# Issuing the key pages of a paged cache from ScalarE instead of GpSimd

## The edit

ScalarE issues the 64 key pages too, on the queue that carries the value pages, one chunk after the chunk in which VectorE uses the slot; the wait for the slot is the same. The first two pages are issued at chunk 19 (FIRST - 5). GpSimd keeps the queries, the states and the stores. The load of the next query stays at the chunk of the last key page of a sequence.

```diff
@@ in the ScalarE program @@
+            def load_key(n):
+                if n >= 2:
+                    act.wait_ge(S["page_used"], HEADS + (n - 1) * H_F)
+                number = act.value_load(ptab[0:1, n:n + 1], min_val=0, max_val=NPOOL - 1)
+                act.dma_start(page[:, n % 2, :], a["cache_k"][ds(number, 1)].rearrange("o s c -> s (o c)")).then_inc(page_in[n % 2], 16)
+
             def sample_step(c):
+                if c == FIRST - 5:
+                    act.wait_ge(S["ptab_in"], 32)
+                    load_key(0)
+                    load_key(1)
+                for p, at in enumerate(KEY_AT):
+                    m = due(c, at + 1)
+                    if m is not None and m * NPG + p + 2 < DEC * NPG:
+                        load_key(m * NPG + p + 2)
                 for i, at in enumerate(VALUE_AT):
                     m = due(c, at + 1)
                     if m is not None and m * NPG + 2 * i + 2 < DEC * NPG:
                         load_value(m * NPG + 2 * i + 2)
                         load_value(m * NPG + 2 * i + 3)
                 if c == phKV.number(1, 5):
-                    act.wait_ge(S["ptab_in"], 32)
                     act.wait_ge(S["decay_ps"], 1)
@@ in the GpSimd program @@
-            def load_key(n):
-                if n >= 2:
-                    pool.wait_ge(S["page_used"], HEADS + (n - 1) * H_F)
-                number = pool.value_load(ptab[0:1, n:n + 1], min_val=0, max_val=NPOOL - 1)
-                pool.dma_start(page[:, n % 2, :], a["cache_k"][ds(number, 1)].rearrange("o s c -> s (o c)")).then_inc(page_in[n % 2], 16)
...
-            load_key(0)
-            load_key(1)
             pool.wait_ge(S["q_stored"], 16)
             load_query(0)
             for c in range(FIRST, phYF.chunk0):
-                for p, at in enumerate(KEY_AT):
-                    m = due(c, at)
-                    if m is not None and m * NPG + p + 2 < DEC * NPG:
-                        load_key(m * NPG + p + 2)
-                    if p == NPG - 1 and m is not None and m + 1 < DEC:
-                        load_query(m + 1)
+                m = due(c, KEY_AT[-1])
+                if m is not None and m + 1 < DEC:
+                    load_query(m + 1)
```

## The program it belongs to

```python
def fox_sample(q, k_new, v_new, logf_new, k_past, v_past, logf_past):
    p_len, t = k_past.shape[1], q.shape[1]
    c = jnp.cumsum(jnp.concatenate([logf_past.astype(jnp.float32), logf_new.astype(jnp.float32)], axis=1), axis=1)
    c_t = jnp.swapaxes(c, 1, 2)
    c_q = c_t[:, :, p_len:]
    s_past = jnp.einsum('bqhd,bkhd->bhqk', q, k_past).astype(jnp.float32)
    ...
    p = jax.nn.softmax(sc, axis=-1).astype(v_new.dtype)
    return jnp.einsum('bhqk,bkhd->bqhd', p[..., :p_len], v_past) + jnp.einsum('bhqk,bkhd->bqhd', p[..., p_len:], v_new)
...
    k_past = cache_k[l][page_table].reshape(dec_b, past_len, H_F, D_F)
    v_past = cache_v[l][page_table].reshape(dec_b, past_len, H_F, D_F)
```

## The kernel as it stood

| | before |
|---|---|
| median of 3 runs, us | 1810.81 (1809.78 to 1812.62) |
| the profiled execution, us | 1811.19 |
| its span in the profile, us | 1809.2 |
| mean granted TensorE clock | 0.991 |
| busy: TensorE / VectorE / ScalarE / GpSimd | 97% / 57% / 43% / 6% |
| queue of SyncE (weights): MB, share of 16 engines | 289.14, 51.0% |
| queue of GpSimd (software): MB, share | 70.67, 11.5% |
| queue of ScalarE: MB, share | 33.68, 5.2% |

### Its profile

The page is one execution under the profiler, slowest core; times in us unless marked ns, Lnnn a source line. Parts: engine busy times, 40 slices in busy tenths (PEclk is TensorE's granted clock), DMA queues, the critical chain, the costliest instruction groups (busy, mean ns, idle before and its releaser), DMA issues.

```text
span 1809.2 us, 37858 instructions
## 1 busy us (share of the span) xinstructions
PE 1756.0 (97%) x14274; PEld 1703.4 (94%) x14274; DVE 1024.6 (57%) x2102; ACT 781.7 (43%) x924; POOL 109.6 (6%) x166
## 2 busy tenths in 40 slices
PE   6999999999899999999999999999999999999996
PEld 5999989989799899999899999999999999999995
DVE  6447675775765535666765566654444444444554
ACT  5444433434334333343554555644333344433333
POOL 3001100000101000000110111100000000000000
PEclk9999999999999999999999999999999999999998
DMA  7558688797899975555365799965556555555551
GB/s 207 159 183 290 200 280 303 259 318 256 295 354 360 313 226 190 172 181 174 123 204 174 254 288 291 290 209 170 180 179 190 176 180 179 176 176 183 176 161 49
DMA packets 319029, 394.84 MB, mean 218 GB/s; under 512 B 14768, under 2 KB 291760, under 8 KB 318792
## 3 DMA queue, kind: packets, MB, share of 16 engines
q1 hardware_dynamic: 289760, 289.14, 51.0%
q0 software_dynamic: 19600, 70.67, 11.5%
q10 hardware_dynamic: 9568, 33.68, 5.2%
HBM read 379.60 MB, written 13.84 MB: 217 GB/s over the span
## 4 chain that ended last, share of the span: by engine, by line
PE 86%; DVE 5%; DMA 5%; ACT 2%; issue 1%; ACTq 0%; POOLq 0%; SPq 0%; DVEq 0%
PE acc L570 26%; PE acc L571 26%; PE acc L575 26%; DMA raw<-in_w_in 3%; DMA page<-in_cache_k 2%; DVE pagesum L1413 1%; DVE wlo L495 1%; PE X L925 1%; PE X L699 1%; ACT whi L490 1%; DMA page<-in_cache_v 0%; DVE uT L1729 0%; PE X L531 0%; PE X L814 0%; PE X L807 0%
## 5 line engine op out<-in xcount | busy, mean ns | idle before, releaser
L495 DVE TENSOR_TENSOR wlo<-raw,whi 128x1024 fp32r<-128x1024 f32 (+1 forms) x552 | 661.7, 1204 | 584.9 <-ACT whi L490 578.6
L490 ACT ACTIVATE whi<-raw 128x1024 fp32r<-128x1024 f32 (+1 forms) x552 | 571.7, 1040 | 679.2 <-PE acc L575 578.3
L570 PE MATMUL acc<-x_hi,whi 128*128 128x264 f32 x1664 | 416.7, 285 | 6.2 <-POOL x_lo L1937 3.7
L571 PE MATMUL acc<-x_lo,whi 128*128 128x264 f32 x1664 | 415.9, 285 | 0.0
L570 PE MATMUL acc<-hT_hi,whi 128*128 128x264 f32 x1408 | 363.3, 292 | 0.0
L571 PE MATMUL acc<-hT_lo,whi 128*128 128x264 f32 x1408 | 355.3, 287 | 0.0
L570 PEld LDWEIGHTS acc<-x_hi,whi 128*128 128x128 f32 x1664 | 314.6, 189 | 6.8 <-issue 4.1
L571 PEld LDWEIGHTS acc<-x_lo,whi 128*128 128x128 f32 x1664 | 316.0, 190 | 0.0
L570 PEld LDWEIGHTS acc<-hT_hi,whi 128*128 128x128 f32 x1408 | 268.7, 191 | 8.4 <-issue 7.3
L571 PEld LDWEIGHTS acc<-hT_lo,whi 128*128 128x128 f32 x1408 | 270.0, 192 | 0.6 <-issue 0.5
L575 PE MATMUL acc<-x_hi,wlo 128*128 128x264 f32 x1664 | 238.1, 285 | 0.0
(11 more groups left out here) (336 smaller groups left out, 1526.5 us busy)
## 6 DMA issues: line engine op xcount, KB each, us to landing
raw<-in_w SPq DMA_DIRECT2D x256, 512.0 KB, 4.0
raw<-in_w_in SPq DMA_DIRECT2D x176, 512.0 KB, 6.4
page<-in_cache_k POOLq DMA_DIRECT2D x64, 512.0 KB, 6.3
page<-in_cache_v ACTq DMA_DIRECT2D x64, 512.0 KB, 6.2
raw<-in_w_out SPq DMA_DIRECT2D x32, 512.0 KB, 3.7
raw<-in_w_pg SPq DMA_DIRECT2D x32, 512.0 KB, 4.4
raw<-in_w_ret_proj SPq DMA_DIRECT2D x16, 512.0 KB, 3.4
raw<-in_w_fox_proj SPq DMA_DIRECT2D x16, 512.0 KB, 3.4
```

The lines of the kernel that those rows point to most:

```text
L490: nc.scalar.activation(whi[:, s, 0:k, :], raw[:, s, 0:k, :], ACT.Copy).then_inc(S["hi_made"], 1)
L495: nc.vector.tensor_tensor(wlo[:, s, 0:k, :], raw[:, s, 0:k, :], whi[:, s, 0:k, :].bitcast(F32), ALU.subtract).then_inc(S["lo_made"], 1)
L570: mm(acc[c.acc][:, m, 0:T], w, xh[:, c.kt0 + t, :], start=c.first and t == 0, stop=False)
L571: mm(acc[c.acc][:, m, 0:T], w, xl[:, c.kt0 + t, :], start=False, stop=False)
```

## Timing with the edit

Run time went up by 0.55%.

The kernel with the change took 1820.74 us (median of 4, 1818.89 to 1823.01), the kernel before 1810.30 us (4 runs, 1808.89 to 1812.62): slower, ratio 1.0055, 95% interval 1.0041 to 1.0068. Predicted were 1812 us, range 1802 to 1823.

What follows compares the result with a forecast made beforehand. The prediction took TensorE to bound the kernel nearly throughout. Keys behind value pages (+2 to +5 us), less 2 us for earlier issue and the freed queue, summed to +1 us: 1812 us, range 1802 to 1823.

Steps and rivals of the forecast that it cites:

- The sum behind the likeliest time: Whole kernel: +2 to +5 us for keys behind value pages, less 2 us for earlier issue and freed queue: +1 us.
- standing ready was counted as free: ScalarE at key slots: waits when the slot comes free, issues as early or tenths earlier; -0.5 us in each of eight sequences.
- The term for the shared queue: ScalarE's queue: keys behind value pairs, 0 to 3 us later; 8 to 16 us of VectorE's waiting, +2 to +5 on TensorE.
- The strongest way to slower: ScalarE, held by a late page, issues values and splits late; 2 us more per sequence, 1827 us; slower 0.37.
- the hold: Theory after the result: in-order ScalarE stands at a key slot not free; value pages with free slots stand behind it.
- The gain that was expected: Key pages issued earlier, at most -4 us of VectorE's waiting; queries, states, stores no longer behind keys, smaller; counted -2 us.
- the strongest way to faster: One page queue less: weights land sooner (first half), most of TensorE's 9.4 us idle comes back; 1803 us; faster 0.30.
- the other two explanations: Theories after the result: later pages wait for earlier in one queue; each key issue takes ScalarE time, so splits come late.
- queue and issue cost: Those two theories, with 56 of 64 key pages still on ScalarE: no better than 1812 us, up to 1818 us.

## Afterwards

### Why the range held and the likeliest time was 9 us too low

- **The main cause.** The change makes ScalarE slower to issue the value pages, not the key pages. ScalarE's program runs in order, and in three of the eight reloads of a sequence the wait for VectorE to finish with a key slot now stands ahead of a pair of value pages whose slots are free. With the kernel before and only those waits put into ScalarE's program at those three places (every transfer on its old queue) the time was 1817.59 us, ratio 1.0058 (1.0038 to 1.0079); the whole change measured 1.0055 (1.0041 to 1.0068). The same waits in the other five places gave 1.0017 (1.0006 to 1.0029). TensorE waited 12.6 us for value pages in the first, 13.0 us with the change, 2.6 us in the second and 4.2 us before.
- **Why the range held.** Its upper end, 1823 us, made room for a slower outcome of this kind. The sum behind the likeliest time, +1 us, did not contain it, and one of its terms came out the other way; so the range is not a confirmation of the sum.
- **The step that failed: standing ready was counted as free.** The prediction said that ScalarE "would stand waiting when the slot comes free, and could issue as early or some tenths earlier". That part is right: in the trace the key page went out 0.71 us after its slot was free, against 1.18 us on GpSimd before. But its sum priced the waiting only from the key page's side. In one stretch of the trace after, the slots of two value pages came free at 384.29 us, ScalarE ended its splits at 385.54, the key slot ahead of them came free at 389.71, and the value pages went out at 391.77, where TensorE then waited for both.
- **The term for the shared queue had the wrong sign in the change.** It was expected that keys would stand behind value pages, 0 to 3 us later each, with 8 to 16 us more of VectorE's waiting, of which +2 to +5 us would reach TensorE. VectorE's waiting for keys fell from 23.9 to 6.3 us and keys landed in 4.4 us instead of 6.3, because in this program the key issue comes first in the step and the value pages second. With the order turned round the expected loss appeared: 30.9 us of VectorE's waiting, 14.8 us of TensorE's behind the last key pages, 1822.65 us.
- **The strongest way to slower was the right mechanism with the wrong weight.** It named ScalarE held by a wait, with values and splits late, at 2 us in each of eight sequences, 1827 us. Measured for everything together: 10.4 us, 1.3 us a sequence, and the hold belonged into the sum. The trace of before had the sign of it: a value pair was reissued 0.31 us after its slots were free and used again 12.2 us after them; issue of the second page (1.06 us) and landing (6.2 us) leave an estimated 12.2 - 0.3 - 1.1 - 6.2 = 4.6 us. In the trace after, that pair went out 7.5 us after its slots were free.
- **The gain that was expected did come.** Earlier key pages, and queries that no longer stand behind them, took TensorE's wait behind the last key page from 6.9 us to nothing, and VectorE's wait for queries from 12.8 us to nothing. Of the strongest way to faster the first half came true: chunks of `in_w_in` landed in 5.0 us in place of 6.4. But none of TensorE's idle time in the kernel before, between 130 and 660 us, ended on a weight chunk or its rounded part, so there was little to win. The gain was outweighed: +8.8 us of waits for value pages, +1.7 us for a result of ScalarE, and 3.6 us more busy time for the same matmuls, which arose in stretches with such waits (granted clock 0.94, 0.89 and 0.74).
- **What is left of the other two explanations.** The time that each key issue takes on ScalarE (1.1 to 1.4 us) is out as the main cause: with four of the reloads two chunks behind, and all 64 key issues still on ScalarE, the time was 1812.75 us, ratio 1.0014 (1.0001 to 1.0027; all intervals are 95%). That key and value pages share a queue is not needed for the loss, since the waits alone make it. But it has a part: at the end of the retention stage a key page went out ahead of a pair of value pages, these landed 8.6 and 10.8 us after their issue in place of 4.3 and 8.8, and TensorE waited 5.5 us for them in place of 3.0, although the key slot had been free for 3.5 us. With that key page issued behind the pair the wait was 3.1 us. How the rest is split between queue and issue stays open; the intervals of the waits alone (at all eight places 1.0046, 1.0031 to 1.0060; at three 1.0058) and of the change (1.0055) overlap. Open too is why the kernel with no key wait ahead of value pages, and the last key page of each sequence back on GpSimd, took 1816.98 us, a time that queue and issue cost had forecast. Its trace shows TensorE waiting 4.8 us for value pages, as the hold had it, but 10.1 us behind the last key page in place of 6.9, although VectorE's own wait for that page was no longer than before (21.7 us in eight sequences, before 23.1).

### What to carry to other kernels

Before a transfer is moved to an engine that issues others, look at what stands behind it in that engine's program, and compare the longest wait ahead of it with the slack of those: here ScalarE's splits stood behind the key products for up to 8.2 us, and the value pages had an estimated 4.6 us to spare. A wait that is harmless on an engine with little else to do (GpSimd, 6% busy) is not harmless in the program of one that feeds two others. When a move makes the waits that it aimed at disappear and the time still rises, read who waits for the engine that took the work over: TensorE's waits, sorted by releaser, gave the answer in two lines.

### What the runs showed that I had not expected

- The same 512 KB key pages landed in 6.3 us from GpSimd's queue and in 4.4 us from ScalarE's with the change, but in 5.5 and 5.6 us from ScalarE's in the two kernels that only shifted their issue (four reloads a chunk later; value pages first). So the queue alone doesn't set it; the order of the issues changed it too.
- GpSimd's busy time fell from 109.6 to 75.6 us, 34 us, which is 64 issues of 0.53 us each; the mean transfer rate over the span did not move (218 and 217 GB/s). The Trainium skill, "DMA: Bandwidth & Descriptors", section "Issuing engines are not separate DMA queues", says that issuing from another engine only saves the time on the sequencer, as all transfers share the same 16 DMA engines. The trace agrees as far as GpSimd goes, and here the time was saved on an engine that had little else to do.
- 5.5 us without work in a stretch of 20 us came with a mean granted clock of 0.74, and over the span 4.0 us more of idle time came with 3.6 us more of busy time for the same matmuls. This part scatters: the kernel with four reloads two chunks behind had the same idle time as the change (57.0 and 57.2 us) and 7.4 us less busy time, at a mean clock of 0.994 against 0.990.
